# The second feed-forward's down projection by seven products of quarters, with VectorE's side sums and five weight slots

**Trace summary.** How to read it: one execution, slowest core, us unless ns; L and a number is a source line. 1 busy time by engine, 2 the same in 40 slices (tenths; PEclk the granted TensorE clock), 3 DMA queues, 4 the chain that set the end, 5 groups by cost and what they waited for, 6 DMA issues and landing times. The chain is left out here.

```text
span 3914.5 us, 53757 instructions
## 1 busy us (share of the span) xinstructions
PE 3693.0 (94%) x20308; PEld 2897.9 (74%) x20308; DVE 2197.1 (56%) x3827; ACT 1607.5 (41%) x2993; POOL 744.4 (19%) x533
## 2 busy tenths in 40 slices
PE   8999999998998798999999989999979988999998
PEld 5787888785766675888888857767667766778886
DVE  3343332325365748666653264666666658777777
ACT  4365222314456415333331163555433315446443
POOL 1000000463002214333210140111333321000012
PEclk9999999998999998999999999999989999999999
DMA  2111111582111113223242012111121105898662
GB/s 89 33 33 46 41 43 44 199 308 84 47 45 58 49 38 108 73 95 99 100 151 94 25 52 58 49 52 52 57 80 48 53 23 192 305 306 284 204 208 93
DMA packets 189792, 393.25 MB, mean 100 GB/s; under 512 B 27992, under 2 KB 34072, under 8 KB 189544
## 3 DMA queue, kind: packets, MB, share of 16 engines
q1 hardware_dynamic: 189544, 389.93, 29.6%
HBM read 293.85 MB, written 97.98 MB: 100 GB/s over the span
## 5 line engine op out<-in xcount | busy, mean ns | idle before, releaser
L1897 PE MATMUL b_ffn_space<-b_ffn_in_hi,b_ffn_wh 128*128 128x512 f32 x896 | 351.9, 393 | 9.3 <-DVE b_ffn_wl L1819 8.7
L1899 PE MATMUL b_ffn_space<-b_ffn_in_hi,b_ffn_wl 128*128 128x512 f32 x896 | 350.2, 391 | 0.0
L1594 PE MATMUL b_ffn_space<-b_ffn_in_hi,b_ffn_wh 128*128 128x512 f32 x728 | 284.1, 390 | 2.0 <-DVE b_ffn_in_x_low L1454 2.0
L1596 PE MATMUL b_ffn_space<-b_ffn_in_hi,b_ffn_wl 128*128 128x512 f32 x728 | 283.1, 389 | 0.0
L1350 ACT ACTIVATE b_ffn_wh<-b_ffn_raw 128x512 fp32r<-128x512 f32 (+1 forms) x152 | 93.6, 619 | 296.4 <-PE b_ffn_space L1622 165.4
L1897 PEld LDWEIGHTS b_ffn_space<-b_ffn_in_hi,b_ffn_wh 128*128 128x128 f32 x896 | 168.7, 188 | 51.7 <-issue 13.3
L1898 PE MATMUL b_ffn_space<-b_ffn_in_x_low,b_ffn_wh 128*128 128x512 f32 x512 | 202.3, 395 | 0.0
L1899 PEld LDWEIGHTS b_ffn_space<-b_ffn_in_hi,b_ffn_wl 128*128 128x128 f32 x896 | 168.8, 188 | 36.4
L1356 DVE TENSOR_TENSOR b_ffn_wl<-b_ffn_raw,b_ffn_wh 128x512 fp32r<-128x512 f32 (+1 forms) x152 | 118.0, 777 | 118.0 <-ACT b_ffn_wh L1350 116.3
L1819 DVE TENSOR_TENSOR b_ffn_wl<-b_ffn_raw,b_ffn_wh 128x512 fp32r<-128x512 f32 x224 | 159.8, 715 | 16.2 <-ACT b_ffn_wh L1813 16.0
L762 PE MATMUL na_feed_acc<-b3v_x_hi,na_feed_wh 128*128 128x512 f32 x384 | 164.5, 428 | 2.4 <-DVE na_feed_wl L745 2.4
(11 more groups left out here) (709 smaller groups left out, 9839.5 us busy)
## 6 DMA issues: line engine op xcount, KB each, us to landing
b_ffn_raw<-w SPq DMA_DIRECT2D x96, 256.0 KB, 3.9
b_ffn_raw<-w_ffn SPq DMA_DIRECT2D x44, 512.0 KB, 4.3
b_out_block<-w SPq DMA_DIRECT2D x40, 512.0 KB, 5.4
sums_ahead<-b_out_block SPq DMA_DIRECT2D x40, 512.0 KB, 4.1
b_ffn_raw<-sums_ahead SPq DMA_DIRECT2D x80, 256.0 KB, 4.2
b3f_y<-w SPq DMA_DIRECT2D x24, 512.0 KB, 6.5
b_ffn_sums<-b3f_y SPq DMA_DIRECT2D x24, 512.0 KB, 3.9
b_ffn_raw<-b_ffn_sums SPq DMA_DIRECT2D x48, 256.0 KB, 4.0
```

Of the source, the lines that this page charges most:

```text
L1594: self.nc.tensor.matmul(acc, self.weights.wh[w][:, wk], high[:, k], start=(k == 0), stop=False)
L1596: last = self.nc.tensor.matmul(acc, self.weights.wl[w][:, wk], high[:, k], start=False, stop=(k == FAST_ROWS - 1))
L1897: self.nc.tensor.matmul(acc, self.weights.wh[w][:, wk], high[:, k], start=(k == 0), stop=False)
L1899: last = self.nc.tensor.matmul(acc, self.weights.wl[w][:, wk], high[:, k], start=False, stop=(k == FAST_ROWS - 1))
```

**Starting point.**

| what | before |
|---|---|
| runs, median of 3 | 3925.13 us |
| the profiled execution's own time | 3916.15 us |
| its span | 3914.5 us |
| mean granted TensorE clock | 0.972 |
| PE busy | 3693.0 us (94%) |
| DVE busy | 2197.1 us (56%) |
| ACT busy | 1607.5 us (41%) |
| POOL busy | 744.4 us (19%) |
| DMA moved | 393.25 MB |

**Reference program.**

```python
def _hybrid_layer(x, p_i, ...):
    ...
    x = _layer_norm(ALPHA * x + mix, ln1_g, ln1_b)
    gate_ff, up_ff = jnp.split(x @ w_ffn_in, 2, axis=-1)      # 1024 -> 2 x 2816
    ffn = (jax.nn.silu(gate_ff) * up_ff) @ w_ffn_out          # 2816 -> 1024
    ple = jax.nn.sigmoid(x @ w_ple_gate) * (p_i @ w_ple_proj)
    return _layer_norm(ALPHA * x + ffn + ple, ln2_g, ln2_b)
```

**Modification.** The down projection is now computed by seven products as well. Each chunk of K is cut into two halves of 4, 4 or 3 blocks, and the two output blocks of a pair and the two halves of the tokens make the quarters. The four weight sums of each of 12 weight groups and the four input differences of each of 11 hidden groups are made by VectorE in a side tile of [128, 4, 512], one job of four operations each, loaded from and stored to DRAM (`SideSums`, one job per at least 17 us of plan time). The weights' ring in this feed-forward goes from seven slots to five, and in the second part the weights come as single tiles, eight in flight. VectorE adds each of the seven products to one or two output quarters or to a shared tile, and GpSimd's closing sums are per 512 columns. In the third feed-forward the loads of the side tile are issued 9.0 instead of 4.5 us of plan time ahead of their use.

```diff
-    def __init__(self, nc, ph, name, tiles, sources, out, stored, begin, step, each):
+    def __init__(self, nc, ph, name, tiles, sources, out, stored, begin, step, each, before=4.5):
         self.nc, self.tiles, self.sources, self.out, self.stored = nc, tiles, sources, out, stored
-        self.begin, self.step, self.each = begin, step, each
+        self.begin, self.step, self.each, self.before = begin, step, each, before
...
-            yield self.at(n) - 4.5 + 2 * self.each * (1 - h)
+            yield self.at(n) - self.before + 2 * self.each * (1 - h)
...
+class GatedPlan(SevenPlan):
+    def __init__(self, pairs, sizes, starts):
+        self.pairs, self.sizes, self.chunks = pairs, sizes, len(sizes)
+        self.order = [(s, o) for o in FAST_FIRST for s in (0, 1)] + [(s, o) for s in (0, 1) for o in FAST_REST]
+        self.order += [(s, o) for s in range(2, pairs) for o in FAST_ORDER]
+        self.ups = len(self.order)
+        self.order += [(pairs + FAST_ROWS * c + p, o) for c in range(self.chunks) for o in FAST_ORDER for p in range(FAST_ROWS)]
+        self.pos = {step: n for n, step in enumerate(self.order)}
...
+    def rows(self, s):
+        return FAST_ROWS if s < self.pairs else self.sizes[self.chunk(s)] // 2
+    def steps(self, s, o):
+        return range(self.rows(s))
+    def width(self, s):
+        return 2 * P * self.rows(s)
...
-            for k in range(FAST_ROWS):
+            for k in range(self.plan.rows(s)):
...
+class GatedWeights(FastWeights):
+    TILES = 8
+    def __init__(self, nc, ph, plan, sources, quarter, slots, begin, step):
+        super().__init__(nc, ph, plan, sources, slots, begin, step)
+        self.quarter = quarter
+        self.tile_landed = [ph.sem(f"tile_landed{i}") for i in range(self.TILES)]
+    def tile(self, n):
+        i = (n - self.plan.ups) % self.TILES
+        return i, self.raw[i // 4][:, i // 2 % 2, i % 2 * HALF:i % 2 * HALF + P * self.plan.rows(self.plan.order[n][0])]
+    def source(self, s, o):
+        return super().source(s, o) if s < self.plan.pairs else self.tile(self.plan.pos[s, o])[1]
+    def loads(self, sp):
+        for s in range(self.plan.pairs):
+            if s >= 2:
+                last = self.last(s - 2)
+                yield self.derived_at(last) + 1.5
+                sp.wait_ge(self.low_done, last + 1)
+            else:
+                yield -20.0 + s
+            for i in range(2):
+                sp.dma_start(self.raw[s % 2][:, i, :], self.sources[s][i]).then_inc(self.landed[s % 2], 16)
+        for n in range(self.plan.ups, len(self.plan.order)):
+            i, tile = self.tile(n)
+            if n < self.plan.ups + self.TILES:
+                last = self.last(max(s for s in range(self.plan.pairs) if s % 2 == i // 4))
+            else:
+                last = n - self.TILES
+            yield self.derived_at(last) + 1.5
+            sp.wait_ge(self.low_done, last + 1)
+            sp.dma_start(tile, self.quarter(sp, *self.plan.order[n])).then_inc(self.tile_landed[i], 16)
...
+class SideSums:
+    WEIGHTS = (1, ((3, 2, 3, ALU.add), (2, 0, 2, ALU.subtract), (0, 3, 0, ALU.subtract), (1, 1, 0, ALU.subtract)))
+    HIDDEN = (0, ((0, 1, 0, ALU.subtract), (1, 3, 1, ALU.subtract), (3, 3, 0, ALU.subtract), (2, 2, 3, ALU.subtract)))
+    PLACE = {"T1": 0, "T3": 1, "T4": 2, "T2": 3}
+    def __init__(self, nc, ph, tile, each, early):
+        self.nc, self.tile, self.each, self.early, self.jobs = nc, tile, each, early, []
+        self.landed, self.stored = ([ph.sem(f"side_{what}{h}") for h in range(2)] for what in ("landed", "stored"))
+        self.made = ph.sem("side_made")
+    def job(self, at, kind, halves, out, width, ready):
+        self.jobs.append((at, *kind, halves, out, width, ready))
+    def loads(self, sp, second):
+        for n, (at, opens, steps, halves, out, width, ready) in enumerate(self.jobs):
+            h = 1 - opens if second else opens
+            yield at - self.early + 2 * self.each * second
+            if n:
+                sp.wait_ge(self.stored[h], 16 * n)
+            ready(sp)
+            sp.dma_start(self.tile[:, 2 * h:2 * h + 2, 0:width], halves[h]).then_inc(self.landed[h], 16)
+    def stores(self, sp, second):
+        for n, (at, opens, steps, halves, out, width, ready) in enumerate(self.jobs):
+            h = 1 - opens if second else opens
+            yield at + 0.3 + 2 * self.each * (1 + second)
+            sp.wait_ge(self.made, 4 * n + 2 + 2 * second)
+            sp.dma_start(out[:, 2 * h:2 * h + 2, :], self.tile[:, 2 * h:2 * h + 2, 0:width]).then_inc(self.stored[h], 16)
+    def sync(self, sp):
+        return [self.loads(sp, False), self.loads(sp, True), self.stores(sp, False), self.stores(sp, True)]
+    def wait(self, engine, jobs):
+        for h in range(2):
+            engine.wait_ge(self.stored[h], 16 * jobs)
+    def sums(self, engine, unit):
+        for n, (at, opens, steps, halves, out, width, ready) in enumerate(self.jobs):
+            for i, (to, a, less, op) in enumerate(steps):
+                yield at + self.each * i
+                if i < 2:
+                    h = opens if i == 0 else 1 - opens
+                    engine.wait_ge(self.landed[h], 16 * n + 16)
+                if i:
+                    engine.wait_ge(self.made, 4 * n + i)
+                to, a, less = (self.tile[:, q, 0:width] for q in (to, a, less))
+                unit.tensor_tensor(to, a, less, op).then_inc(self.made, 1)
...
-    plan = FastPlan(PAIRS, KTS, {0: 22.0, 4: 45.0})
+    plan = GatedPlan(PAIRS, KTS, {0: 22.0, 4: 45.0})
+    CHUNKS, ends = len(KTS), [sum(KTS[:c + 1]) for c in range(len(KTS))]
     sources = [(d["w_pleg"][2 * s], d["w_pleg"][2 * s + 1]) for s in range(GATES)]
     sources += [(d["w_ffn"][2 * j], d["w_ffn"][2 * j + 1]) for j in range(PAIRS - GATES)]
-    sources += [(d[f"w_ffo{c}"][2 * j], d[f"w_ffo{c}"][2 * j + 1]) for c in range(len(KTS)) for j in range(DT // 2)]
-    hidden = nc.dram_tensor(f"{name}_hidden", (D_FF2, S), F32, kind="Internal").ap()
+    quarters = nc.dram_tensor(f"{name}_quarters", (FAST_ROWS * CHUNKS, P, 4, HALF), F32, kind="Internal").ap()
+    differences = nc.dram_tensor(f"{name}_differences", (FAST_ROWS * CHUNKS, P, 4, HALF), F32, kind="Internal").ap()
+    weight_sums = [nc.dram_tensor(f"{name}_wsums{c}", (FAST_ROWS, P, 4, P * KTS[c] // 2), F32, kind="Internal").ap() for c in range(CHUNKS)]
     plain = nc.dram_tensor(f"{name}_plain", (P, DT, S), F32, kind="Internal").ap()
     g, b = cols["ln1_g2"], cols["ln1_b2"]
     left, right = slice(0, HALF), slice(HALF, S)
     with Phase(nc, name) as ph:
-        weights = FastWeights(nc, ph, plan, sources, 7, 12.2, 0.66)
+        side = SideSums(nc, ph, ph.sb("side", [P, 4, HALF]), 0.8, 9.0)
+        def place(j):
+            c = next(c for c in range(CHUNKS) if j < ends[c])
+            i, k = divmod(j - ends[c] + KTS[c], KTS[c] // 2)
+            return c, FAST_ROWS * c + k, i
+        def quarter_of(sp, s, o):
+            c, p = plan.chunk(s), (s - PAIRS) % FAST_ROWS
+            size = P * KTS[c] // 2
+            if o in FAST_SUMS:
+                side.wait(sp, FAST_ROWS * c + p + 1)
+                return weight_sums[c][p][:, WeightSums.PLACE[o], :]
+            i, q = {"A11": (0, 0), "A12": (0, 1), "A22": (1, 1)}[o]
+            return d[f"w_ffo{c}"][2 * p + i][:, q * size:(q + 1) * size]
+        weights = GatedWeights(nc, ph, plan, sources, quarter_of, 5, 12.2, 0.66)
...
-        spilled = FastHidden(nc, ph, plan, inputs, hidden, stored)
-        products = FastProducts(nc, ph, plan, inputs, weights, spilled, space)
-        made = {"A12": products.c11_done, "A22": products.c21_done, "S1": products.c22_done, "S4": products.c12_done}
+        def block_stored(sp, j):
+            sp.wait_ge(t1_out, 16 * (j + 1))
+            for i in range(min(j + 1, 2)):
+                sp.wait_ge(u_out[i], 16 * ((j - i) // 2 + 1))
+        for c in range(CHUNKS):
+            for p in range(FAST_ROWS):
+                rows = [d[f"w_ffo{c}"][2 * p + i].rearrange("p (q s) -> p q s", q=2) for i in range(2)]
+                side.job(75.0 + 17.0 * (FAST_ROWS * c + p), SideSums.WEIGHTS, rows, weight_sums[c][p], P * KTS[c] // 2, lambda sp: None)
+        groups = [(c, k) for c in range(CHUNKS) for k in range(KTS[c] // 2)]
+        for c, k in groups:
+            g, last = FAST_ROWS * c + k, ends[c] - KTS[c] // 2 + k
+            side.job(max(side.jobs[-1][0] + 17.0, plan.end(GATES + last, "S4") + 16.0), SideSums.HIDDEN, [quarters[g][:, 2 * h:2 * h + 2, :] for h in range(2)],
+                     differences[g], HALF, lambda sp, last=last: block_stored(sp, last))
+        kept = {o: quarters[:, :, q, :] for o, q in (("B11", 0), ("B21", 2), ("B22", 3))}
+        kept |= {o: differences[:, :, q, :] for o, q in SideSums.PLACE.items()}
+        def stored(sp, c, operand):
+            block_stored(sp, ends[c] - 1)
+            if operand in SideSums.PLACE:
```

(141 more changed lines are left out.)

46 lines of the change are left out of this document (22 added, 24 removed).

**Effect.** The edit saved 1.0% of the run time.

Four runs of the changed kernel took 3879.65 to 3896.22 us with a median of 3889.35 us; the kernel before has a median of 3927.38 us over its four runs. The ratio is 0.9898, with a 95% interval of 0.9880 to 0.9916, that is 40 us less (33 to 47); the two medians lie 38 us apart. The profiled execution took 3888.34 us, its span is 3886.8 us.

A forecast was written before the change was run, and what follows sets the result against it. TensorE was taken to bound the second feed-forward. From 3925.1 us, 30.1 for saved matmuls and 6 for the third feed-forward's earlier loads came off, 6 for new stalls came on: 3895 us, range 3884 to 3912.

The forecast's parts named there:

- The saved matmuls: Second feed-forward's second part: 132 fewer matmuls at 0.228 us each save 30.1 us, all on the path.
- New waits: Second feed-forward: VectorE's work bunches where the parts meet and in the short last chunk, with five slots; 6 us of stalls.
- The place at the border: Where the second feed-forward's two parts meet: VectorE's work was expected to bunch, within the 6 us of new stalls.
- the short last chunk: Second feed-forward's second part: the other place where VectorE's work was expected to bunch, within the 6 us of new stalls.
- VectorE's 199 us of work in the second part: Second feed-forward's second part: 289 VectorE operations of about 0.69 us, 199 us for TensorE's 210 us.
- The strongest way to the other side: Second feed-forward: VectorE's waiting side adds delay low weights, 49 us lost, 3938 us; slower by over 0.3% got 0.03.
- The third feed-forward: Side tile's loads issued 4.5 us earlier remove most of TensorE's 8.7 us and VectorE's load waits; 6 us back.
- The tail of block sums: Block sums at the end of the second feed-forward: their changed tail was taken as nothing.
- The extra transfers: Additional transfers that come with the change: their cost was taken as nothing.

**Why the prediction was right, and which terms were off.**

The forecast was 3895 us with a range of 3884 to 3912: 30.1 us less for matmuls saved, 6 us more for new waits, 6 us less in the third feed-forward. Measured were 3889.35 us. The main cause of the measured 40 us (33 to 47) is the 132 matmuls of 128x512 that seven products save in the down projection of the second feed-forward. With this part of the change alone the kernel was 30 us faster (ratio 0.9923, 0.9908 to 0.9937). The second cause is the third feed-forward's side loads, issued 9.0 instead of 4.5 us ahead: alone they gave a ratio of 0.9959 (0.9946 to 0.9971).

- **The saved matmuls, 30.1 us forecast.** Right. The price of 0.228 us for one was the stage's own length over its count, 240.5 us / 1056, and not the 389 ns of the matmul's row, which overlap the neighbours. The stage took 215.1 us afterwards; with the last side jobs and the later operands' rounding moved back in the order, and so without such waits, it took 211.6 us, against 924 x 0.228 = 210.7.
- **New waits, 6 us forecast.** Near in size: three waits with 3.5 us of idle time in the second part, which ended 4.4 us above 924 x 0.228, and 0.7 us more in the first part. Those 0.7 us are the shorter ring's: the kernel before with five slots and nothing else has them too (518.75 against 518.09 us). The place at the border was right, the short last chunk had no wait. The mechanism was only half named. Two waits were VectorE's bunch, as forecast: four low operands and a sum between two low weights, and four side adds ahead of them, without which the same sequence ran about 2.9 us sooner and held nothing up. The third, the longest with 1.71 us, was ScalarE: it stood 8.69 us at the rounding of an operand that was not needed until the next chunk, with a high weight behind it. With that rounding 7 us later in the order the third wait went and the first two stayed; with the last side jobs moved too, no wait was left.
- **VectorE's 199 us of work in the second part, as forecast.** Too much: it was 175.3 us. The number of operations came out as forecast, 289, though not their kinds: seven low operands and three low weights were made before the part began, and seven side adds and four other operations stood in it. The size of one was off: 0.69 us is the length of its row, but unbroken ones start 0.60 us apart, and 175.3 / 289 is 0.61. So VectorE had more room than was thought.
- **The strongest way to the other side: five slots, and side adds in each of the 26 pairs, up to 49 us lost.** Did not occur. VectorE was busy 403.0 of 518.7 us in the first part, 0.78 as forecast, and TensorE waited for none of its low weights there; nor did it in the kernel before with five slots instead of seven. Load alone did not stop TensorE here; a bunch between two low weights, or a wait in front of one, did.
- **The third feed-forward, 6 us forecast.** The mis-sized term: it took 619.6 instead of 629.1 us, 9.5 us less, and 619.4 with the earlier loads alone. (Over all kept traces: 629.1 to 631.2 us in the three with the loads 4.5 us ahead, 618.6 to 619.7 us in the five with 9.0.) The waits for low weights that went are 6.6 us, in five waits between 3300 and 3565 of the kernel before. What the forecast left out is what a wait costs beyond itself. There are two such costs. First, each wait costs about 0.24 us more than its idle time: here 2.31 us from the last matmul to the second behind the wait, at 3426.77, where two steps of 0.228 us would have done, for 1.61 us of idle time.

```profile
3424.46 0.39 PE L1899 MATMUL b_ffn_space<-b_ffn_in_hi,b_ffn_wl 128*128 128x512 f32 x1
3426.46 0.47 PE L1897 MATMUL b_ffn_space<-b_ffn_in_hi,b_ffn_wh 128*128 128x512 f32 x1 [1.61 <-DVE b_ffn_wl L1819]
```

Second, the clock. Behind the longest wait, 2.70 us, the matmuls of the kernel before start 0.43 us apart for 3 us, at a granted clock of 0.50, the 1.2 GHz level, so that seven of them took 3.0 instead of 1.6 us. Counted by the starts of the matmuls, the five waits cost 9.1 us in all, nearly the whole 9.5:

```profile
3364.00:3367.00 3.00, 0.43 (x2) 0.00 (x1) 2.51 (x5) 1.15 (x2) 0.00 (x0) 0.92 0.42 162
3367.00:3369.00 2.00, 1.87 (x5) 1.51 (x6) 2.00 (x4) 1.47 (x4) 0.00 (x0) 0.50 0.64 214
3369.00:3371.00 2.00, 2.00 (x8) 1.63 (x7) 1.67 (x3) 1.97 (x4) 0.00 (x0) 0.76 1.00 380
```

- **The tail of block sums, taken as nothing.** Missed: it is worth 1.6 us up to the first matmul of the norm behind it, 2.4 instead of 4.0 us, since the last VectorE add and the last GpSimd sum are half as wide.
- **The extra transfers, taken as nothing.** Right for the sum, 457 instead of 393 MB moved, but the third wait hangs on a late one: the load that ScalarE stood for was issued behind a store's landing of 8.9 us and took 8.5 us itself, and the operand loads of 1 MB took 7 to 12 us to land around the border, where the DMA share was 0.98 up to 2047 and 0.84 in the 20 us behind. No run takes the amount of transfers by itself, so how much of the lateness is theirs is not shown.

The stages add up to 0.7 - 25.4 - 1.6 - 9.5 = -35.8 us, against 38 us between the medians. The profiled executions differ by only 27.7 us, mostly since the one of the kernel before was quick: its second feed-forward begins at 1509.0 us, that of the changed kernel at 1513.8, and those of the experiments between 1512.8 and 1518.5, with the same work ahead of them. The stretch between the two feed-forwards (984.1 against 983.2 us) and the one behind the third (35.5 against 34.3 us) were a little longer too, so the 1.6 us gained at the handover do not show in the sum of these two traces.

What stays open: the earlier side loads alone made the whole kernel 16 us faster (11 to 21), while the stage that they touch became 9.7 us shorter against the one trace and 11.8 us against that of the kernel before with five slots. In the same way the seven products alone made it 30 us faster (25 to 36), where the second feed-forward became 23.0 us shorter. No trace shows where the other 4 to 7 us are; the start of the second feed-forward alone moved by 9.5 us between two traces with the same work ahead of it (1509.0 and 1518.5).

Why one late operand holds a weight up: ScalarE's row has 8.69 us of idle time before the rounding, and high weights before and behind it in program order. The Trainium skill, "TensorE: Matmul & The Clock Gate", section "Architectural detail: the array is 16× 32×32, not 1× 128×128", says that ScalarE and VectorE work through their queues strictly first in, first out, while TensorE may pull weight loads forward. The trace agrees for ScalarE: nothing overtook the rounding that waited 8.69 us.

**What to carry to other kernels.**

Price a saved matmul by the length of a stage without waits over its number of matmuls, and price a wait of TensorE by its idle time, the 0.24 us that each cost here on top, and what it does to the clock behind it. Where engines take their work in a fixed order, look at what stands in front of the operand that the bottleneck needs next: here an operand for a later chunk could be rounded 7 us later at no cost, and should not stand, with its load still under way, in front of a weight that is due in a few microseconds. A load of 0.8 on the helper engine was harmless here, and a ring of five instead of seven slots cost 0.7 us, until work was bunched where two stages meet; moving the bunch moved the wait until the order behind it was mended as well.

**What the runs showed of the hardware that was not expected.**

VectorE's adds of 128x512 fp32 are 0.69 us long in their rows, but start 0.60 us apart where nothing is waited for (2046.38, then three from 2046.98 to 2048.79). The Trainium skill, "VectorE: DVE Perf Modes", section "The TRN2 errata — SBUF-src ops pay a fixed extra latency per instruction", gives (N+151)/0.96 ns for one, 691 ns here; the rows agree with that for one operation's length, while a sum over many has to be made with the 0.60 us.

A wait of TensorE in a stage that is otherwise full can cost half to four fifths as much again in clock: about 1.3 us behind the 2.70 us wait of the kernel before, 1.6 behind one of 2.05 and 2.6 behind one of 3.45 us, by the starts of the matmuls. Windows behind the 2.05 us wait of the kernel with the side jobs alone moved, and behind a wait of 3.45 us in the third feed-forward of the kernel with the seven products alone:

```profile
2121.00:2123.00 2.00, 1.65 (x5) 1.35 (x6) 2.00 (x5) 0.11 (x1) 0.00 (x0) 0.69 0.40 60
2123.00:2125.00 2.00, 2.00 (x7) 1.54 (x6) 2.00 (x5) 0.00 (x0) 0.00 (x0) 0.50 0.93 321
2125.00:2127.00 2.00, 2.00 (x10) 1.67 (x9) 2.00 (x4) 0.00 (x0) 0.00 (x0) 0.96 0.97 284
```

```profile
3350.00:3352.00 2.00, 1.69 (x4) 1.43 (x5) 2.00 (x5) 1.50 (x3) 0.00 (x0) 0.50 0.64 209
3352.00:3354.00 2.00, 2.00 (x6) 1.52 (x6) 1.82 (x3) 1.94 (x5) 0.00 (x0) 0.50 1.01 367
3354.00:3356.00 2.00, 2.00 (x7) 1.56 (x6) 1.24 (x3) 2.00 (x4) 0.00 (x0) 0.53 0.92 296
```

The granted clock went to 0.50, the 1.2 GHz level, for 3 to 6 us behind the waits of 2.05, 2.70 and 3.45 us. Behind the 1.71 us wait of the changed kernel it stayed at 1.00.
